# Routing and the start of the experts: modulation products in halves, token rows stored in three pieces, eight slot searches behind the first weight unit

**Profiler page.** One profiled execution on the slowest core, in us unless ns is written; L12 is line 12 of the kernel. 1 busy time (PEld: TensorE's weight loads), 2 busy tenths in 40 slices (PEclk: granted clock), 3 DMA queues, 4 the chain that ended last, 5 costly groups with the idle time before them and its releaser, 6 DMA issues. The chain is left out here.

```text
span 2995.6 us, 44932 instructions
## 1 busy us (share of the span) xinstructions
PE 2747.7 (92%) x17992; PEld 2177.7 (73%) x17992; DVE 1982.5 (66%) x2647; ACT 1453.3 (49%) x1706; POOL 427.4 (14%) x164
## 2 busy tenths in 40 slices
PE   6998999697798999999889899996978899999997
PEld 5996778696786666666589777886967766666664
DVE  3216556756737888999742374666656489988996
ACT  3214444432225777777531144443322377777773
POOL 0000000010012333433000000000100223333420
PEclk8999999898998999999989999998989799999997
DMA  8202212134948999999742111222276499999993
GB/s 313 71 29 90 58 55 62 48 92 174 384 149 302 378 390 385 389 383 387 257 157 72 53 51 56 58 62 58 82 274 247 153 337 385 388 387 387 388 389 122
DMA packets 374814, 636.67 MB, mean 213 GB/s; under 512 B 12800, under 2 KB 124416, under 8 KB 373632
## 3 DMA queue, kind: packets, MB, share of 16 engines
q1 hardware_dynamic: 368704, 614.13, 56.7%
q0 software_dynamic: 5952, 20.32, 2.8%
HBM read 588.80 MB, written 50.86 MB: 214 GB/s over the span
## 5 line engine op out<-in xcount | busy, mean ns | idle before, releaser
L2355 DVE TENSOR_TENSOR w_lo<-expert_raw,w_hi 128x2048 fp32r<-128x2048 f32 x382 | 863.6, 2286 | 72.3 <-ACT w_hi L2294 71.6
L2294 ACT ACTIVATE w_hi<-expert_raw 128x2048 fp32r<-128x2048 f32 x384 | 736.4, 1919 | 286.1 <-PE ps L2188 271.5
L2186 PE MATMUL ps<-w_hi,xe_hi 128*80 128x512 f32 x1024 | 408.4, 399 | 0.0
L2187 PE MATMUL ps<-w_lo,xe_hi 128*80 128x512 f32 x1024 | 404.5, 395 | 0.0
L2188 PE MATMUL ps<-w_hi,xe_lo 128*80 128x512 f32 x1024 | 401.7, 392 | 0.0
L2147 POOL DMA_INDIRECT h<-tok_rows,rows x32 | 270.7, 8459 | 217.8 <-DMA sum_rows<-h,rows 182.7
L1640 PE MATMUL ps<-branch_mix_hi,merge_w_hi 128*128 128x320 f32 x512 | 168.0, 328 | 51.9 <-DVE merge_w_lo L1754 44.9
L2188 PEld LDWEIGHTS ps<-w_hi,xe_lo 128*80 128x80 f32 x1024 | 152.7, 149 | 85.9 <-issue 1.6
L849 PE MATMUL ps<-h_hi,attention_gate_w_hi 128*128 128x320 f32 x640 | 206.6, 323 | 6.2 <-DVE attention_gate_w_lo L836 6.2
L524 PE MATMUL ps<-h_hi,in_w_hi 128*128 128x320 f32 x640 | 200.1, 313 | 12.8 <-DVE h_lo L591 12.8
L2186 PEld LDWEIGHTS ps<-w_hi,xe_hi 128*80 128x80 f32 x1024 | 152.8, 149 | 79.8 <-issue 1.4
(11 more groups left out here) (347 smaller groups left out, 5517.7 us busy)
## 6 DMA issues: line engine op xcount, KB each, us to landing
expert_raw<-in_exp_w_gate SPq DMA_DIRECT2D x64, 2048.0 KB, 11.0
expert_raw<-in_exp_w_up SPq DMA_DIRECT2D x64, 2048.0 KB, 10.3
expert_raw<-in_exp_w_down SPq DMA_DIRECT2D x64, 2048.0 KB, 11.2
mod_raw<-in_mod_w SPq DMA_DIRECT2D x18, 2048.0 KB, 12.4
in_raw<-in_w_mix SPq DMA_DIRECT2D x20, 1024.0 KB, 5.5
attention_gate_raw<-in_w_in SPq DMA_DIRECT2D x80, 256.0 KB, 3.5
gate_tanh_back<-gate_rows SPq DMA_DIRECT2D x64, 320.0 KB, 8.3
gate_rows<-cq SPq DMA_DIRECT2D x40, 320.0 KB, 2.3
```

What stands on the lines that cost most here:

```text
L2186: pe.matmul(ps[0:SLOTS, bank, :], hi[:, k, :], whi[:, s, w, :], start=(k == 0), stop=False)
L2187: pe.matmul(ps[0:SLOTS, bank, :], hi[:, k, :], wlo[:, s, w, :], start=False, stop=False)
L2294: act.activation(whi[:, (2 * i + kh) % SPLIT], raw[:, i % RAW, KH * kh:KH * kh + KH], ACT.Copy).then_inc(hi_ready, 1)
L2355: v.tensor_tensor(wlo[:, s], raw[:, i % RAW, KH * kh:KH * kh + KH], whi[:, s].bitcast(F32), ALU.subtract).then_inc(lo_ready, 1)
```

**Old kernel.**

- time, median of 3: 2997.32 us (2996.1 to 2998.39)
- the profiled execution: time, span: 2997.74 us, 2995.6 us
- busy: TensorE, VectorE, ScalarE, GpSimd: 92%, 66%, 49%, 14% of the span
- first layer, 885 to 960 us: TensorE busy, its granted clock, DMA: 62.26 us, 0.80, 298 GB/s
- first layer, 960 to 1460 us: the same: 500.00 us, 1.00, 384 GB/s
- second layer, 2366 to 2440 us: the same: 62.91 us, 0.73, 316 GB/s
- second layer, 2440 to 2960 us: the same: 512.89 us, 0.99, 369 GB/s
- remainder of a half unit on VectorE, mean: 2.286 us
- a search's five matmuls (eight searches in 5.49 us): 0.69 us
- store of token rows (1280 KB): issue to landing: 4.8 to 6.1 us, median 5.7

**Task.**

```python
def expert_choice_ffn(h, router_w, w_gate, w_up, w_down):      # 16 experts, D = F = 1024
    tok = h.reshape(n, d)
    aff = jax.nn.softmax((tok @ router_w).astype(jnp.float32), axis=-1)
    top_aff, top_idx = lax.top_k(aff.T, cap)                   # 64 of 512, 16 of 128 tokens per expert
    xe = tok[top_idx]
    hid = jax.nn.silu(jnp.einsum('ecd,edf->ecf', xe, w_gate)) * jnp.einsum('ecd,edf->ecf', xe, w_up)
    ye = jnp.einsum('ecf,efd->ecd', hid, w_down) * top_aff[..., None].astype(h.dtype)
    return jnp.zeros_like(tok).at[top_idx.reshape(-1)].add(ye.reshape(-1, d))

# trunk_layer
m = jax.nn.silu(c_vec) @ lp['mod_w'] + lp['mod_b']             # modulation; the next layer's is begun early
h = rmsnorm(x, lp['norm2']) * (1 + sc2) + sh2
x = x + g2 * expert_choice_ffn(h, ...)
```

**Modification.** In `route`, the first modulation product moves ahead of the transposes of the affinities; the other three are cut into halves, one behind each of the first six transposes; their columns go to another PSUM bank, the last of them behind the slot transposes. The token rows are stored in pieces of 4, 2 and 2 feature blocks. The load of weight unit 2 is issued right after the first piece; that of unit 3 moves into `experts`, behind the first gather. The slot positions are copied ahead of the bias and gain of the modulation.

In `experts`, TensorE does eight searches, the first token transpose, unit 0, the other eight searches, then unit 1. VectorE makes the remainder of unit 0's first half (GpSimd did) and of the tokens ahead of the second eight comparisons, and unit 1's remainder behind them. The comparisons 8 to 15 use four places; from the fifth on one waits for an earlier search.

```diff
-    def products(self, pe, i):
+    def products(self, pe, i, first=0, end=None):
...
-        for kk in range(rows):
+        for kk in range(first, end):
...
+    STORES = ((0, 4), (4, 6), (6, 8))
...
-            for half in range(2):
-                sp.wait_ge(tok_copied, KD // 2 * (half + 1))
-                d = slice(half * (D // 2), (half + 1) * (D // 2))
+            for a, z in STORES:
+                sp.wait_ge(tok_copied, z)
+                d = slice(a * P, z * P)
                 sp.dma_start(rows[:, :, d], htok[:, :, d]).then_inc(rows_out, 16)
-            for u in range(2, EXPERT_RAW[1]):
-                load_expert(sp, io, g, layer, 0, u // 2, u % 2, u)
-            sp.wait_ge(rows_out, 32)
+                if a == 0:
+                    load_expert(sp, io, g, layer, 0, 1, 0, 2)
+            sp.wait_ge(rows_out, 16 * len(STORES))
...
+            if more:
+                part.products(pe, 0)
             pe.wait_ge(aff_ready, 1)
...
-                if more and k in (1, 2):
-                    part.products(pe, k - 1)
-                if more and k in (5, 6):
-                    part.columns(pe, k - 5)
-                    part.products(pe, k - 3)
-            if more:
-                part.columns(pe, 2)
-                part.columns(pe, 3)
+                if more and k in (2, 4, 6):
+                    pe.wait_ge(left_copied, 1)
+                    part.columns(pe, k // 2 - 1)
+                if more and k < 6:
+                    i, half = divmod(k + 2, 2)
+                    part.products(pe, i, part.rows_of // 2 * half, part.rows_of // 2 * (half + 1))
...
             last.then_inc(slot_turned, 1)
+            if more:
+                part.columns(pe, MOD_A - 1)
...
-                if more and k in (3, 4):
-                    copy_rows(k - 3)
-            if more:
-                copy_rows(2)
-                copy_rows(3)
+                if more and k in (0, 2, 4, 6):
+                    copy_rows(k // 2)
...
+            v.wait_ge(slot_turned, 1)
+            v.tensor_copy(pos[:], ps[:, 3, SLOT:SLOT + NT * NE].rearrange("p (a b) -> p a b", a=NT))
             if more:
                 v.wait_ge(vec_loaded, 16)
                 part.add_bias(v)
                 part.gain(v, g["gs1"][:], 8, V_N1)
-            v.wait_ge(slot_turned, 1)
-            v.tensor_copy(pos[:], ps[:, 3, SLOT:SLOT + NT * NE].rearrange("p (a b) -> p a b", a=NT))
...
-    PICKS, TURN_AT = 10, 10
+    FIRST_PICKS = 8
...
-        picks = wlo[:, 2:4].rearrange("p a b c -> p (a b c)")[:, 0:PICKS * NT * SLOTS].rearrange("p (n t s) -> p n t s", n=PICKS, t=NT)
+        first_picks = wlo[:, 2:4].rearrange("p a b c -> p (a b c)")[:, 0:FIRST_PICKS * NT * SLOTS].rearrange("p (n t s) -> p n t s", n=FIRST_PICKS, t=NT)
+        later_picks = [a.rearrange("p k s -> p (k s)")[:, 0:NT * SLOTS].rearrange("p (t s) -> p t s", t=NT)
+                       for a in (xhi[:, 1], xlo[:, 1], hhi[:], hlo[:])]
...
-            if e >= PICKS:
-                eng.wait_ge(picked, e - PICKS + 1)
+            if e >= FIRST_PICKS + len(later_picks):
+                eng.wait_ge(picked, e - len(later_picks) + 1)
...
+            sp.wait_ge(xe_loaded[0], layer * (8 * NE) + 16)
+            load(0, UP, 1, 3)
             for u in range(LEAD):
                 sp.wait_ge(lo_ready, 2 * (u + 1))
                 load(1, GATE, u, u)
...
-                if e == 0:
-                    pool.wait_ge(hi_ready, 1)
-                    pool.tensor_tensor(wlo[:, 0], raw[:, 0, 0:KH], whi[:, 0].bitcast(F32), ALU.subtract).then_inc(first_lo_ready, 1)
...
-            for e in range(TURN_AT):
+            for e in range(FIRST_PICKS):
                 find(e)
             turn_tokens(0, 0)
-            for e in range(TURN_AT, NE):
+            pe.wait_ge(xlo_ready, 1)
+            unit(0, 0, -LEAD, 0, xhi[:, 0], xlo[:, 0])
+            for e in range(FIRST_PICKS, NE):
                 find(e)
-            pe.wait_ge(xlo_ready, 1)
-            pe.wait_ge(first_lo_ready, 1)
-            for i in range(LEAD):
+            for i in range(1, LEAD):
                 unit(0, 0, i - LEAD, i, xhi[:, 0], xlo[:, 0])
...
-            for e in range(2, NE):
-                if e == NE - 2:
-                    tokens_lo(1, 0)
+            for e in range(2, FIRST_PICKS):
                 pick(v, e).then_inc(pick_ready, 1)
-            v.wait_ge(first_lo_ready, 1)
-            v.sem_inc(lo_ready, 1)
+            split_lo(0, 0, -2, 0, 1)
+            tokens_lo(1, 0)
             split_lo(0, 0, -2, 1, 2)
+            for e in range(FIRST_PICKS, NE):
+                pick(v, e).then_inc(pick_ready, 1)
+            v.wait_ge(picked, FIRST_PICKS)
+            split_lo(0, 0, -1)
             v.wait_ge(picked, NE)
...
-            split_lo(0, 0, -1)
             split_lo(0, 0, UP0)
```

More of the change, by code:

```diff
@@ L381, in __init__ @@
         self.parts, self.held = 4 // self.blocks, held
-        self.slots = slots
+        self.slots, self.rows_of, self.columns_bank = slots, KD // self.parts, bank
         self.rows = sb(name + "_mod_rows", [P, 2, P])
@@ L391, in columns_place @@
     def columns_place(self):
-        return self.g["ps"][:, self.bank, 256:256 + 2 * self.blocks * self.n]
+        return self.g["ps"][:, self.columns_bank, 256:256 + 2 * self.blocks * self.n]
     def load(self, sp, i):
@@ L402, in load @@
             self.raw_loaded[i % n], 16)
-    def products(self, pe, i):
+    def products(self, pe, i, first=0, end=None):
         n, rows = len(self.slots), KD // self.parts
+        end = rows if end is None else end
         if i >= self.held:
@@ L415, in products @@
                                  self.slots[i % n][:, k, b * P:(b + 1) * P], start=(kk == 0), stop=(kk == rows - 1))
-        last.then_inc(self.sums_done, 1)
+        if end == rows:
+            last.then_inc(self.sums_done, 1)
     def copy(self, v, i):
@@ L1837, in route @@
         (spread_done, spread_ready, logit_ready, logit_turned, arg_ready, exp_done, aff_ready, aff_turned, slot_ready, slot_turned,
-         left_init, info_ids, info_hi, xn_ready, h_ready, h_prompt_ready, tok_turned, tok_copied, rows_out, vec_loaded, raw_read) = (
+         left_init, info_ids, info_hi, xn_ready, h_ready, h_prompt_ready, tok_turned, tok_copied, rows_out, vec_loaded, raw_read, left_copied) = (
             sem("route_" + n) for n in (
@@ L1841, in route @@
                 "slot_turned", "left_init", "info_ids", "info_hi", "xn_ready", "h_ready", "h_prompt_ready", "tok_turned", "tok_copied",
-                "rows_out", "vec_loaded", "raw_read"))
+                "rows_out", "vec_loaded", "raw_read", "left_copied"))
         chain = Count(sem("route_vector_chain"))
@@ L1847, in route @@
                               [g[n][:, i] for n in ("mod_raw", "merge_raw") for i in range(2)], 0, 2, held=MOD_A)
+            part.columns_bank = 2
         @block.sync
@@ L1998, in _ @@
             chain.mark(v.tensor_copy(left[0:NE], ps[0:NE, 2, 0:SAMPLE]))
-            link(v.tensor_copy(left[32:48, 0:PROMPT], ps[32:48, 2, 0:PROMPT]))
+            v.tensor_copy(left[32:48, 0:PROMPT], ps[32:48, 2, 0:PROMPT]).then_inc(left_copied, 1)
+            v.wait_ge(left_copied, 1)
+            v.wait_ge(chain.sem, chain.n)
             for _r in range(CAP_S // 8):
@@ L2064, in experts, with pick_place @@
         pos, info = g["pos"], g["tok_info"]
-        picks = wlo[:, 2:4].rearrange("p a b c -> p (a b c)")[:, 0:PICKS * NT * SLOTS].rearrange("p (n t s) -> p n t s", n=PICKS, t=NT)
+        first_picks = wlo[:, 2:4].rearrange("p a b c -> p (a b c)")[:, 0:FIRST_PICKS * NT * SLOTS].rearrange("p (n t s) -> p n t s", n=FIRST_PICKS, t=NT)
+        later_picks = [a.rearrange("p k s -> p (k s)")[:, 0:NT * SLOTS].rearrange("p (t s) -> p t s", t=NT)
+                       for a in (xhi[:, 1], xlo[:, 1], hhi[:], hlo[:])]
+        def pick_place(e):
+            return first_picks[:, e] if e < FIRST_PICKS else later_picks[(e - FIRST_PICKS) % len(later_picks)]
         found = {"first": ps[0:SLOTS, 6, 0:4], "second": ps[0:SLOTS, 7, 0:4],
@@ L2071, in found_of @@
             return early[e] if e < 2 else found["others"][:, e]
-        pick_ready, picked, rows_ready, slots_done, first_lo_ready = (
-            sem("choose_" + n) for n in ("pick_ready", "picked", "rows_ready", "slots_done", "first_lo_ready"))
+        pick_ready, picked, rows_ready, slots_done = (
+            sem("choose_" + n) for n in ("pick_ready", "picked", "rows_ready", "slots_done"))
         def pick(eng, e):
-            if e >= PICKS:
-                eng.wait_ge(picked, e - PICKS + 1)
-            return eng.tensor_tensor(picks[:, e % PICKS], cst[:, C_SLOT + 1:C_SLOT + 1 + SLOTS].unsqueeze(1).broadcast_to([P, NT, SLOTS]),
+            if e >= FIRST_PICKS + len(later_picks):
+                eng.wait_ge(picked, e - len(later_picks) + 1)
+            return eng.tensor_tensor(pick_place(e), cst[:, C_SLOT + 1:C_SLOT + 1 + SLOTS].unsqueeze(1).broadcast_to([P, NT, SLOTS]),
```

(12 more changed lines are left out.)

**Estimate beforehand.** TensorE sets the pace in the expert loop (busy 500.0 of 500 us), so only the first units' start counts. First layer 1 us gained, second 1.5 us lost: about 2997 us, range 2989 to 3005.

**Effect.** Run time stayed within half a per cent, up by 0.16%.

| | before | after |
|---|---|---|
| time, median of 20 runs | 2998.09 us (2996.0 to 3000.52) | 3002.42 us (2998.91 to 3007.65) |
| ratio to before, 95% interval | | 1.0016, 1.001 to 1.0023 |
| span of the profiled execution | 2995.6 us | 2999.6 us |

A forecast was written before the change was run, and what follows sets the result against it.

The forecast's parts named there:

- Unit 0 does start 2.8 and 2.9 us sooner: Expert stage: unit 0 no longer waits for the last searches and can follow the token remainders, 2.8 us sooner.
- the chain: Between units 0 and 1: eight searches, the last four of their comparisons waiting for TensorE, then unit 1's weight remainder.
- some 5 us between the units: Expert stage: predicted gap between units 0 and 1 from the searches, waiting comparisons and late remainder, some 5 us.
- The shorter gather: First gather to TensorE's first transpose: 6.4 us beside two weight loads; with only one left, about 2 us less.
- the net of the order: Expert stage: unit 0 2.8 us sooner against some 5 us between units 0 and 1, net 2 us lost.
- strongest way to a slower time: TensorE's clock falls in the searches and a later load reaches the loop: 4 to 5 us a layer, 3006 us.
- the stores behind the weight load: Routing stage: 4.7 MB from the first store on, about 13.7 us; 1 us gained in first layer, 1.5 lost in second.
- The copies that feed the last store: Routing stage, first layer: spreading the products makes these copies end perhaps 2 us sooner.
- The later load behind unit 1's remainder: Expert stage: this load, issued some 5 us later, reaches the loop; part of the 3006 us slower case.

**Why the prediction was wrong.**

The kernel before takes 2998.1 us, the change 3002.4 us; the prediction was 2997 us and no change that counts.

**The main cause: the order of searches and weight units at the head of the expert stage.** Put alone on the kernel before, with the old stores and loads, that order took 3005.4 us (ratio 1.0024, interval 1.0013 to 1.0034), 7.1 us more; the routing part of the change alone took 3000.2 us (1.0008, 0.9999 to 1.0017). Unit 0 does start 2.8 and 2.9 us sooner behind the tokens' transpose (first and second layer), as the prediction said. But from its start to the first unit of the loop it takes 20.1 and 20.4 us instead of 14.2 and 14.0. Eight searches (each a comparison on VectorE and five small matmuls on TensorE) stand between unit 0 and unit 1, the first two loads of weights that TensorE multiplies. Their last four comparisons have no free place for their results until TensorE has done a search behind unit 0, VectorE stands 3.4 us, and the remainder that unit 1 needs is made only after them: a gap of 4.8 us between the units. With places for all eight comparisons the gap was 2.8 us, the way to the loop 2.6 and 3.1 us shorter, and the kernel took 2995.1 us. So of the 3.1 and 3.6 us that the order costs per layer from the transpose on, that wait, with the clock that falls behind it, is most.

**The second cause, of no less weight in the whole change: the 2 MB weight load ahead of the late stores.** With that load alone moved behind the last store the kernel took 2995.3 us (0.9989, 0.998 to 0.9998). By the medians either repair by itself takes the change below the kernel before; by the time from the routing stage's norms to the loop, both layers together, only this one does (108.3 us against 110.9 before and 117.9 in the change), and places for all comparisons leave 112.6. The two together were not run.

**What the prediction had right.** It named the chain (searches, comparisons that wait for TensorE, the late remainder) and its size, "some 5 us between the units". The loop over experts took 525.78 to 525.81 us in every profile, so whatever its start loses is lost. The shorter gather was given as 2 us (the prediction read 6.4 us for the old one, the rows show 6.7) and measured 1.7 and 1.6: with the old two weight loads beside the gather, and the new order of searches, the transpose came 8.6 and 8.5 us behind the first comparison, with the new loads 6.9 us.

**A step that failed: the net of the order, "2 us lost" a layer.** It measured 3.1 and 3.6 us lost. The missing term is the clock, which the prediction named only as its strongest way to a slower time: the granted clock fell from 1.00 to 0.50 (2.4 to 1.2 GHz) while the searches and the wait passed. In the changed kernel 18 and 20 matmuls of the two units took the long time (0.63 us, starting 0.43 us apart, instead of 0.39 us, 0.23 us apart), before 13 and 12: five and eight times 0.2 us, 1.0 and 1.6 us. With the gap of 4.8 us and the 2.8 and 2.9 us that unit 0 gains this gives 3.0 and 3.5 us. The Trainium skill, page "TensorE: Matmul & The Clock Gate", section "What's actually happening", says that the throttled state is the default and that activity releases it; this kernel's rows agree: in both layers unit 1 began at the lower level behind the searches and the wait, and the clock rose while it ran.

**The other step that failed, by slightly more: the stores behind the weight load.** The prediction had the stores and the load between them, 4.7 MB, take 13.7 us from the first store's issue, 1 us gained in the first layer and 1.5 us lost in the second. To the landing of the last piece it was 15.9 and 16.1 us, 297 and 293 GB/s where the prediction's 13.7 us mean 344; and 0.1 and 3.5 us were lost. The copies that feed the last store ended 3.5 us sooner in the first layer, where 2 had been guessed, and the load took all of it back: that the first layer came out nearly even is this cancellation. That the load is what the stores wait for is shown: with the load issued behind the last store, and nothing else changed, the pieces landed 3.5 to 4.9 us after their issue, where the two late ones of the first layer had taken 10.2 us (median), and the first comparison came 5.0 and 5.5 us sooner. The Trainium skill, page "DMA: Bandwidth & Descriptors", section "Queues, rings and completion order", says that on each DMA engine the descriptors of a queue are consumed in ring order; these landing times agree.

**The sum.** The prediction's terms give 0.5 us lost from the routing stage's start to the loop, over both layers; by the two profiles it was 7.0 us: the stores 3.6, the order 6.7, less 3.4 for the gather. Of the 6.5 us between them the stores are 3.1, the order 2.7 and the gather 0.7. The median lost 4.3. The rest of the program was 3.0 us shorter in the profile after; six profiles range over 3.6 us there, so this is left as scatter and not explained. Two halves add up badly: the order alone cost 7.1 us, the routing part alone 1.9, together 4.3. The shorter gather pays only if eight and not ten searches stand ahead of the transpose, and the eight only if the gather is short. The later load behind unit 1's remainder, the other half of the prediction's way to slower, cost nothing: the loop's time did not change.

**What to carry to other kernels.**

Work put between two units of a saturated engine is paid in full, and more if its inputs wait for that engine: count the places its producer has before it must wait, and what the producer does behind it. A transfer that nobody waits for yet does not belong ahead of one that a barrier waits for in the same queue; a smaller last piece gains nothing there. The old order did its last searches while TensorE had to wait for the token remainder anyway; the new one leaves 1.65 us of that wait idle and pays for the searches later. Before moving work, ask which wait it fills where it stands.

**What was not expected of the hardware.**

The granted clock does not fall behind every such row of searches. In the run in which every later comparison had a place of its own it fell to a mean of 0.55 in the three microseconds behind the searches of the first layer and stayed at 1.00 through the same searches in the second, where it had risen only late in unit 0 (14 long matmuls there, against 7 in the first layer); the view by stretches, first and second layer (the second's searches run from 2403.88 to 2406.70 us):

```profile
934.00:937.00 3.00, 3.00 (x40) 2.84 (x38) 1.67 (x1) 1.91 (x1) 0.00 (x0) 1.00 1.01 392
937.00:940.00 3.00, 3.00 (x13) 1.95 (x13) 2.58 (x6) 0.00 (x0) 0.00 (x0) 0.55 0.02 6
...
2402.00:2405.00 3.00, 3.00 (x26) 2.30 (x24) 1.72 (x1) 1.84 (x2) 0.00 (x0) 1.00 1.03 384
2405.00:2408.00 3.00, 3.00 (x32) 2.57 (x32) 1.12 (x1) 0.98 (x1) 0.00 (x0) 1.00 0.08 29
2408.00:2411.00 3.00, 3.00 (x15) 1.94 (x14) 3.00 (x7) 1.24 (x1) 1.20 (x1) 1.00 0.20 35
```

The two layers needed 15 and 14 long matmuls all the same, 8 of them in unit 1 in the first and none in the second.
